# The second span's pooling in twelve parts beside the first span's gates, its values over u, its small products behind the last branch product

## The diff under test

It does four things. The second span's twelve parts of pooling stand one to a unit at GA and GB of dc 2 to 7 of the first span, where they stood two to a unit from GA of dc 1 to the last PM. Its pooled groups are written over the first half of the u tiles they come from. Its four PM stand behind the last branch product of the first span, ahead of the first O. SP waits for four pooled groups, and no more for eight, ahead of the third span's x, and the residual rows move from g7 to o0 in SP's loop, in the first span behind a wait for the last of the moved PM. The planner's costs are unchanged; with the units moved, steps 21, 22, 26 and 27 stand one or two units from where they stood.

```diff
@@ UNITS
-        if _p == 0 and _dc in (1, 2):
-            _add("PM", _dc - 1, 4)
+        if _p == 0 and _dc == 1:
+            _add("PM", 0, 4)
         if _dc:
             for _k, _kind in enumerate(("BP", "BS")):
                 UNITS.append((_kind, _p, _dc - 1, 0))
                 if _dc >= 7 and _p + 2 < NP:
                     UNITS.append(("T1", _p + 2, 2 * (_dc - 7) + _k, 0))
+    if _p == 0:
+        _add("PM", 1, 4)
     for _t in range(4):
         _add("O", _p, 2, _t)
@@ POOL_AT
+OVER_U = (1,)
 for _p in range(NP):
     for _k in range(12):
-        _at = AT_U[("U", _p, 0, 0)] + (4 + _k // 2 + 2 * _p if _p < 2 else 4 + _k)
+        if _p == 0:
+            _at = AT_U[("U", 0, 0, 0)] + 4 + _k // 2
+        elif _p == 1:
+            _at = AT_U[("GA" if _k % 2 == 0 else "GB", 0, 2 + _k // 2, 0)]
+        else:
+            _at = AT_U[("U", _p, 0, 0)] + 4 + _k
         POOL_AT.setdefault(_at, []).append((_p, _k // 3, _k % 3))
@@ build_nc
-        def plt_of(p):
-            return ATB[:, 2048:4096] if p == 1 else ATB[:, 0:2048]
+        def plt_of(p, g):
+
+            if p in OVER_U:
+                return upool(p, g)[:, 0:256].bitcast(BF16)
+            return ATB[:, g * 512:(g + 1) * 512]
@@ tensor
-                    i = e.matmul(bank(u), WPM[:, a * 128:(a + 1) * 128], plt_of(p)[:, a * 512:(a + 1) * 512], start=True, stop=True)
+                    i = e.matmul(bank(u), WPM[:, a * 128:(a + 1) * 128], plt_of(p, a), start=True, stop=True)
@@ vector, pooling
-                out = plt_of(p)[:, g * 512:(g + 1) * 512]
+                out = plt_of(p, g)
@@ sync
                 if kind == "g" and i == 4 and p + 2 < NP:
                     if p == 0:
-                        e.wait_ge(plt, 8)
+                        e.wait_ge(plt, 4)
...
                 if kind == "g" and i == 7:
                     if p == 0:
                         for b in range(1, 4):
                             e.dma_start(out=GN[:, b * 1024:(b + 1) * 1024], in_=gains_d[b]).then_inc(s_gain[b], 16)
+                if kind == "o" and i == 0:
+                    if p == 0:
+                        e.wait_ge(dmm, DONE[("PM", 1, 3, 0)])
                     else:
                         e.wait_ge(s_out, 64 * p)
                     for t in range(4):
```

## What the kernel has to compute

```
h      = rmsnorm(x) * g_pre_mix
u,q,k,v = h @ w_in                                   # 4 x 512 columns
pool_g = mean of the last (2, 4, 8, 16) rows of u's group g  -  u     # 4 groups of 128 channels
y_pool = (concat(pool_g @ w_pool_mix[g]) * pool_scale) @ w_br_pool
y_sb   = stick_breaking_attention(q, k, v) @ w_br_sb   # 8 heads of 64
ga, gb = sigmoid(h @ w_gate + b_gate)                # 2 x 1024 columns
x      = x + rmsnorm((ga * y_pool + gb * y_sb) @ w_out) * g_post_mix
h2     = rmsnorm(x) * g_pre_mlp
x      = x + rmsnorm(relu(h2 @ w_up)**2 @ w_down) * g_post_mlp
```

## The kernel as it stood

| | |
|---|---|
| median of three runs | 1223.2 us (1221.22 to 1223.62) |
| the profiled execution | 1226.29 us, span of its slowest core 1224.8 us |
| spans of the eight cores | 1214.3 to 1224.8 us |
| mean granted clock of TensorE | 0.933 to 0.944 of full speed |
| TensorE busy | 1048.6 us (86%) |
| VectorE busy | 671.4 us (55%) |
| ScalarE busy | 585.2 us (48%) |
| GpSimd busy | 402.0 us (33%) |

### One profiled run, no edit

The page is one execution under the profiler, slowest core; times in us unless marked ns, Lnnn a source line. Parts: engine busy times, 40 slices in busy tenths (PEclk is TensorE's granted clock), DMA queues, the critical chain, the costliest instruction groups (busy, mean ns, idle before and its releaser), DMA issues.

```text
span 1224.8 us, 20315 instructions; the slowest of 8 cores (1214.3 to 1224.8 us)
## 1 busy us (share of the span) xinstructions
PE 1048.6 (86%) x6352; PEld 483.8 (40%) x6352; DVE 671.4 (55%) x897; ACT 585.2 (48%) x1064; POOL 402.0 (33%) x431
## 2 busy tenths in 40 slices
PE   1898477977999988888699988897899998969996
PEld 1443223433444433343344434443444443434442
DVE  2346835686665566478666546655566573253301
ACT  3555353545555435455555544445655643263311
POOL 0133233222434456433233445551233453200003
PEclk9999778888999989899899988998899999989999
DMA  9823179636684917942556373384132302932431
GB/s 225 219 58 73 26 183 207 210 92 135 134 178 103 174 63 218 262 145 104 138 160 164 90 167 113 88 281 144 69 104 104 131 34 83 307 135 104 172 138 69
DMA packets 29864, 171.65 MB, mean 140 GB/s; under 512 B 4288, under 2 KB 4288, under 8 KB 16192
## 3 DMA queue, kind: packets, MB, share of 16 engines
q1 hardware_dynamic: 23184, 129.32, 30.4%
q0 software_dynamic: 6576, 41.03, 20.3%
HBM read 173.62 MB, written 37.75 MB: 173 GB/s over the span
## 4 chain that ended last, share of the span: by engine, by line
PE 61%; DVE 16%; issue 8%; DMA 8%; ACT 4%; POOL 1%; DVEq 1%; POOLq 0%; ACTq 0%; SPq 0%
PE pd L468 19%; PE pd L473 15%; PE pd L450 6%; PE pt L404 4%; DVE RR L708 4%; DMA WS<-w_down 3%; PE pd L463 3%; PE pd L458 3%; PE pd L439 3%; PE po L418 3%; PE pz L393 3%; DMA WS<-w_gb 2%; ACT JK L486 1%; DVE ATB L687 1%; PE pd L442 1%
## 5 line engine op out<-in xcount | busy, mean ns | idle before, releaser
L708 DVE TENSOR_TENSOR_SCAN RR<-pz,RR,MSK 128x512 f32<-128x512 f32 x192 | 235.7, 1269 | 116.7 <-ACT pz L525 114.6
L812 POOL TENSOR_TENSOR AA<-RR 128x1024 bf16<-128x1024 f32 (+3 forms) x160 | 265.1, 1657 | 7.8 <-DVE RR L708 2.4
L473 PE MATMUL pd<-WS,ATB 128*128 128x512 bf16 x1024 | 240.9, 390 | 6.7 <-DMA WS<-w_down 6.7
L468 PE MATMUL pd<-H,WS 128*128 128x512 bf16 x1024 | 234.0, 386 | 2.8 <-ACT H L556 2.5
L525 ACT ACTIVATE pz<-pz 128x512 f32<-128x512 f32 (+3 forms) x320 | 151.4, 514 | 150.6 <-PE pz L393 150.6
L767 DVE TENSOR_TENSOR ATB<-pd,HB 128x512 bf16<-128x512 f32 x128 | 88.1, 689 | 117.2 <-ACT HB L588 117.2
L450 PE MATMUL pd<-HT,WS 128*128 128x512 bf16 x512 | 128.5, 406 | 25.0 <-DMA WS<-w_gb 10.4
L473 PEld LDWEIGHTS pd<-WS,ATB 128*128 128x128 bf16 x1024 | 97.4, 100 | 126.1 <-issue 19.7
L532 ACT ACTIVATE AS<-pt 128x1024 bf16<-128x1024 bf16 (+3 forms) x160 | 144.0, 900 | 5.7 <-PE pt L404 5.6
L468 PEld LDWEIGHTS pd<-H,WS 128*128 128x128 bf16 x1024 | 98.0, 99 | 122.0 <-issue 11.0
L588 ACT ACTIVATE HB<-pd 128x512 f32<-128x512 f32 x128 | 76.5, 597 | 132.3 <-PE pd L468 129.2
(11 more groups left out here) (95 smaller groups left out, 943.5 us busy)
## 6 DMA issues: line engine op xcount, KB each, us to landing
WS<-wbf SPq DMA_DIRECT2D x54, 1024.0 KB, 5.9
wbf<-WS SPq DMA_DIRECT2D x22, 1024.0 KB, 10.2
WS<-wbf SPq DMA_DIRECT2D x20, 768.0 KB, 7.0
WS<-w_up POOLq DMA_DIRECT2D x12, 1024.0 KB, 10.0
WS<-w_down POOLq DMA_DIRECT2D x12, 1024.0 KB, 11.4
WS<-w_gb POOLq DMA_DIRECT2D x12, 768.0 KB, 10.7
X<-x SPq DMA_DIRECT2D x16, 512.0 KB, 11.7
out<-X SPq DMA_DIRECT2D x16, 512.0 KB, 9.3
```

Source lines behind the costliest of these rows:

```text
L468: i = e.matmul(bank(u), wblk(u, 8 * (a % 4) + k), H2[:, k, :], start=k == 0, stop=k == 7)
L473: i = e.matmul(bank(u), AT[:, 8 * (j % 4) + f, a * 128:(a + 1) * 128], wblk(u, 4 * f, 512), start=j % 4 == 0 and f == 0, stop=j % 4 == 3 a ...
L708: e.tensor_tensor_scan(out=r[:, hd, c0 + 1:513], data0=PZ[(2 * n + hd) % 3][:, c0:512], data1=MSK[:, 0:512 - c0], initial=1.0 if t["diag"] ...
L812: e.tensor_tensor(out=AA[n % 3][:, :, c0:512], in0=r[:, :, c0:512], in1=r[:, :, c0 + 1:513], op=ALU.subtract).then_inc(su_d, 1)
```

## Expected

TensorE, busy in 86% of the span, bounds the kernel, so only its idle stretch in the first span's gates can pay. The terms sum to 14.2 us at the end of the gates: 1209.0 against 1223.2, range 1202 to 1218.

## Measured

Change in run time: -0.95%.

The changed kernel took 1213.36 us (median; 1212.91 the lowest) against 1223.41 for the kernel before: a ratio of 0.9905, 95% interval 0.9878 to 0.9933. Timed again in a later session, with the kernel before at 1228.65 us, it came to 0.9894 (0.987 to 0.9917). The forecast was 1209.0 with a range of 1202 to 1218: a gain of 14.2 us was forecast, the medians of the first session say 10, its ratio 11.6, the later ratio of 0.9894 says 13. The ratios compare undisturbed runs alone; in some runs of both kernels the cores of one die had a lower clock. The profiled execution took 1212.91 us, where the one before took 1226.29: these two are 13.4 us apart.

What follows compares the result with a forecast made beforehand.

Steps and rivals of the forecast that it cites:

- The two waits: First span's gates: product of BP dc 0 11.3 us earlier without pooling ahead; GA of dc 3 19 us earlier with early x.
- The weights: Gate weights in the first span: g5 lands at 168 us, so TensorE waits 4 us at GA of dc 5.
- the later casts need not wait: Cast loads of g6 and g7, first span's gates: issued by 161 and 169 us, with no wait forecast.
- The pooling beside the gates: Dc 2 to 7, first span: VectorE becomes the pace; the product of BS dc 7 ends at 205.9, 15.4 us earlier.
- Twelve meetings: Moved pooling parts on VectorE stretched by GpSimd instructions in the gates: 12 at 0.75 us, 9 us, bounds 0 and 18.
- products more than 8 us apart: Sign of being wrong: VectorE's products in the first span's gates over 8 us apart from dc 2 on, through meetings.
- upper bound of 18 us: Cost if all 12 meetings of VectorE's parts with GpSimd in the gates last a whole GpSimd instruction of 1.5 us.
- The small products: Four PM behind the first span's last branch product: O dc 0 of tile 0 ends at 210.3, 14.2 us earlier.
- The residual rows: Loads behind the moved PM land in 10 to 12 us, in time; later spans' removable wait is 0.25 us.
- the wait that the prediction names as a sign of being wrong: A wait for residual rows or U's weights after 208 us; U's weights were held in the range at 0 to 1.
- slower rival: Residual rows need 26.1 us behind the small products, U's weights come some 16 us late: 1225 us, chance 0.05.
- Afterwards: Behind the first span's gates, instructions and not times release all work, so the 14.2 us lead lasts to the end.

Runs made afterwards that it cites:

- the parts back: The changed kernel with the second span's twelve pooling parts where they stood, two to a unit from GA of dc 1: ratio 0.9944 to the kernel before.
- x alone: The kernel before with one edit, SP loading the third span's x after four pooled groups, not eight: ratio 1.001 to the kernel before.
- SP's whole part: The kernel before with x after four pooled groups and the residual rows of all spans at o0: ratio 0.9976 to the kernel before.
- gains early: The changed kernel with the three loads of gains moved ahead of the third span's x in SP's order: ratio 0.9882 to the kernel before.
- without sums: The changed kernel with halo copies and sums of the second span's pooling left out, only each group's last pass computed: ratio 0.9904 to the kernel before.
- both edits: The changed kernel with gains loaded ahead of x and six pooling parts moved into VectorE's earlier gaps: ratio 0.9852 to the kernel before, median 1209.14 us.

## Review

### Why the prediction was right, and where it missed

*The two waits.* Right. The product of BP dc 0 was forecast for 143.0 and came at 143.67, GA of dc 3 for 149.0 and came at 149.37; core 5's lag of 0.5 us is in both. The run with the parts back shows the first wait to be the parts' place. That x alone gives nothing and SP's whole part 2.9 us shows that the early x pays at most with the residual rows out of the way: by itself it left the wait for g5 at 6.00 us.

*The weights.* The term was wrong in place: 4 us were forecast at GA of dc 5, and TensorE waited 4.35 us at GA of dc 6 (3.8 in the mean over the cores). That the size agrees is luck. g5 landed in 11.6 us, at 163.7 and not at 168, and was in time; g6 took 13.2, beside the gains. The step that failed is "the later casts need not wait". The run with gains early shows their part in it: 12.1 us against 8.5.

*The pooling beside the gates.* The products of BS dc 1 to 5 were forecast to end at 149.9, 160.1, 166.8, 179.3 and 186.6, and ended at 150.4, 160.3, 166.9, 175.4 and 185.4; that of dc 7 at 204.3 and not 205.9. The fourth is early because g5 was. Twelve meetings of 0.75 us were forecast, 9 us; seven show in the timeline, with 7.7 us more than the shapes need, so that number and size were both off and their product came out near. The sign "products more than 8 us apart" went against the prediction's own sum, which had 10.2 and 12.5 us in it; the widest that came were 9.9, 8.6 and 9.9. By the page SBUF — State Buffer of the Trainium skill, section "Who interferes with whom", each meeting would cost up to a whole GpSimd instruction; the add of 155.60, at 2.37 us instead of 0.71 beside a subtraction of 1.89, nearly did. The upper bound of 18 us was not reached, as half of the parts met nothing. By an estimate from DMA: Bandwidth & Descriptors, section "Queues, rings and completion order" (the Trainium skill), g5's 7.6 us would have doubled beside SP's queue, to 15.2. It landed in 11.6 us and g6 in 13.2, between the single and the double.

*The small products.* O of tile 0 was forecast to end at 210.3 and ended at about 211, since it ran at the lower clock (granted clock 0.67, 5.30 us for sixteen matmuls). U's first product was forecast for 226.3 and came at 226.11.

*The residual rows.* 10 to 12 us forecast, 8.0 measured, and no first addition waited. U's weights, counted at nothing and held in the range with 0 to 1 us, cost 0.95 us in the mean over the eight cores: none on core 5, 3.51 on core 1. So the wait that the prediction names as a sign of being wrong was there on three cores. The slower rival, with 26.1 us, did not occur. The later spans were mis-sized: for the fourth span 0.25 us from one core's row was 1.0 in the mean over cores in the first session and 2.7 and more in the later ones. The 1.4 us of the second span are not the residual rows' order: with these back at g7 it still took 60.4 us.

*Afterwards.* Only roughly right. In the profiles of the slowest cores the lead of 14.4 us at U was 13.4 at the end. But the runs that lengthened the lead show that it isn't handed on in full: 3 of the 6 us of the run without sums were lost between the second span's first O and the third span's first branch product, and of the 6.6 us of both edits 5.0 are left in the medians. A part of what takes them back is the clock, which no instruction of the order releases. From the second span's first down product to the third span's first branch product a core took 102.8 to 109.6 us in these runs, and the length goes with its granted clock: 103 to 104 us at 0.97, about 109 at 0.92. In the mean over the cores the changed kernel had 105.1 and 104.7 us in its two profiles (0.953 and 0.951), the run without sums 106.6 (0.939). TensorE's waits for w_down there are not longer than before (1.8, 3.1 and 2.3 us on cores 0, 3 and 5 without sums, 3.4, 4.2 and 2.4 before). Why a core's clock is lower there stays open: no run varied this stretch, and the cores of one execution differ in it by more than the kernels do.

*The size.* The forecast of 14.2 us was taken from the slowest core of one execution. This core had 154.3 us in the first stretch, the mean core 151.0; the state after, 139.2 in the mean and 139.4 in core 5, is what the sum gave (154.3 less 14.2 is 140.1). The term mis-sized is the starting point: against the mean core the same working gives 11 us, plus 1.4 and 1.0 in the second and fourth spans that it did not have. In device time the medians fell by 10; the profiled executions are 13.4 us apart, since the one before was itself 3 us above its median. The whole span of the mean core fell by 13.5 us, near the 14.2; that is partly luck, as 2.4 us of it lie in the second and fourth spans. With 10 to 13 us in the two sessions, how much of the shortfall is this term and how much is scatter stays open.

### What to carry to other kernels

Take out work that stands ahead of a product which frees a bank, and take the next two waits behind it into the same change: here the parts' place was worth 0.4 to 0.5%, and the early x by itself nothing. A large load that nobody needs for 60 us is not free if it runs beside small ones that somebody waits for; SP's part of the change, all of it order in a queue, was worth 0.24%. Read a stretch on every core ahead of a sum: the slowest core of one execution is slow for a reason that the change may not touch. Read every core of the run after it too: the wait for U's weights is on three cores and not on the slowest.

### What the runs showed of the hardware

The four residual loads, 2 MB, landed in 26.1 us beside three cast loads and behind three gains, and in 8.0 us with no cast load beside them. A copy of 16 columns on VectorE took 1.26 us at 145.41 and not 0.17, beside GpSimd's add of 145.37 (1.27 us): the small copies meet GpSimd as the adds do. From the first branch product to the first O the eight cores of the changed kernel took 65.1 to 65.8 or 68.2 to 68.3 us, with nothing between. The difference lies at the wait for g6 ahead of GA of dc 6 and in the clock behind it. The three slower cores (1, 3 and 7) waited 4.3 to 4.9 us, and the sixteen matmuls behind the wait took 6.3 to 6.6 us; the others waited 2.7 to 4.35 us, and theirs took 4.9 to 5.3. TensorE's timelines of core 7 and core 0, with granted clocks of 0.54 and 0.67 in these matmuls:

```profile
173.99 6.55 PE L461 MATMUL pd<-HT,WS 128*128 128x512 bf16 x16 [4.31 <-DMA WS<-w_gb]
...
173.03 5.30 PE L461 MATMUL pd<-HT,WS 128*128 128x512 bf16 x16 [2.68 <-DMA WS<-w_gb]
```

Core 5 waited as long as core 7, 4.35 us, and its sixteen matmuls took 4.93 us: the length of a wait alone does not say what it costs. With the gains early the wait for g6 is gone, and all eight cores took 64.8 or 64.9 us.
